# Two transformer blocks on one core: x by tiles, four panels in four banks, norm and gating in parts

**Profiler page.** One profiled execution on the slowest core, in us unless ns is written; L12 is line 12 of the kernel. 1 busy time (PEld: TensorE's weight loads), 2 busy tenths in 40 slices (PEclk: granted clock), 3 DMA queues, 4 the chain that ended last, 5 costly groups with the idle time before them and its releaser, 6 DMA issues.

```text
span 1527.4 us, 21116 instructions
## 1 busy us (share of the span) xinstructions
PE 1444.7 (95%) x9170; PEld 1132.2 (74%) x9170; DVE 798.7 (52%) x1085; ACT 484.5 (32%) x715; POOL 150.9 (10%) x139
## 2 busy tenths in 40 slices
PE   5999999999997999998999999999988999998995
PEld 3677676877766888876878787887876877776784
DVE  5364463645538754534465556555336234566654
ACT  4321222314134343223431221323242232663331
POOL 1120110202011020000200000000140011003012
PEclk9999999999998999999999999999898999999998
DMA  4110101112014224320244524222121323111222
GB/s 157 58 56 29 54 32 42 60 40 70 30 60 148 87 94 152 131 77 15 96 166 163 182 97 165 97 103 97 69 83 56 104 86 107 70 70 55 96 87 80
DMA packets 37579, 134.32 MB, mean 88 GB/s; under 512 B 4046, under 2 KB 5710, under 8 KB 36463
## 3 DMA queue, kind: packets, MB, share of 16 engines
q1 hardware_dynamic: 31392, 112.21, 20.8%
q0 software_dynamic: 1440, 13.63, 2.4%
q10 hardware_dynamic: 4654, 7.13, 1.4%
HBM read 130.86 MB, written 2.10 MB: 87 GB/s over the span
## 4 chain that ended last, share of the span: by engine, by line
PE 66%; issue 15%; DVE 9%; DMA 4%; ACT 4%; POOL 1%; ACTq 0%; POOLq 0%; DVEq 0%
PE bank L361 64%; DMA w_raw<-panels 4%; PE bank L364 1%; DVE w_lo L1241 1%; ACT w_hi L773 1%; POOL acc L1092 1%; ACT scores L773 1%; DVE P L1241 1%; DMA xT<-x 1%; DVE tmp L1241 1%; ACT L773 1%; DVE opA_lo L1249 1%; POOL tmp L1092 0%; DVE P L1249 0%; DVE ada_sum L1249 0%
## 5 line engine op out<-in xcount | busy, mean ns | idle before, releaser
L361 PE MATMUL bank<-opA_hi,w_hi 128*128 128x512 f32 x1104 | 463.2, 420 | 34.4 <-DVE opA_lo L1249 18.3
L1241 DVE TENSOR_TENSOR w_lo<-w_raw,w_hi 128x1024 fp32r<-128x1024 f32 x210 | 261.4, 1246 | 389.8 <-ACT w_hi L773 389.8
L361 PE MATMUL bank<-opA_lo,w_hi 128*128 128x512 f32 x1104 | 441.3, 400 | 0.0
L361 PE MATMUL bank<-opA_hi,w_lo 128*128 128x512 f32 x1104 | 441.0, 399 | 0.0
L773 ACT ACTIVATE w_hi<-w_raw 128x1024 fp32r<-128x1024 f32 x210 | 221.9, 1057 | 452.6 <-DMA w_raw<-panels 449.2
L361 PEld LDWEIGHTS bank<-opA_hi,w_hi 128*128 128x128 f32 x1104 | 210.1, 190 | 99.1 <-issue 37.0
L361 PEld LDWEIGHTS bank<-opA_hi,w_lo 128*128 128x128 f32 x1104 | 210.4, 191 | 51.3
L361 PEld LDWEIGHTS bank<-opA_lo,w_hi 128*128 128x128 f32 x1104 | 210.8, 191 | 45.4 <-issue 2.7
L361 PE MATMUL bank<-opB_hi,w_hi 128*128 128x512 f32 x448 | 179.9, 402 | 4.6 <-DVE xT L1241 4.5
L361 PE MATMUL bank<-opB_hi,w_lo 128*128 128x512 f32 x448 | 178.6, 399 | 0.0
L361 PE MATMUL bank<-opB_lo,w_hi 128*128 128x512 f32 x448 | 178.5, 398 | 0.0
(11 more groups left out here) (277 smaller groups left out, 1434.6 us busy)
## 6 DMA issues: line engine op xcount, KB each, us to landing
w_raw<-panels SPq DMA_DIRECT2D x210, 512.0 KB, 3.4
ada_w<-ada POOLq DMA_DIRECT2D x8, 1536.0 KB, 7.4
xT<-x ACTq DMA_DIRECT2D x1, 2048.0 KB, 11.9
out<-xT SPq DMA_DIRECT2D x8, 256.0 KB, 2.1
xT<-x POOLq DMA_DIRECT2D x2, 512.0 KB, 10.1
xT<-x ACTq DMA_DIRECT2D x2, 512.0 KB, 12.2
memT<-mem ACTq DMA_DIRECT2D x1, 1024.0 KB, 14.2
mats<-mat ACTq DMA_DIRECT2D x1, 672.0 KB, 8.6
```

Source lines behind the costliest of these rows:

```text
L361: return pe.matmul(o, lhsT, rhs, start=start, stop=stop, skip_group_check=True)
L1241: return ve.tensor_tensor(o, a, b, op)
```

**Timings so far.**

- time, median of 3 runs: 1533.34 us (1530.22 to 1534.18)
- the profiled execution's own time: 1528.75 us
- its span: 1527.4 us
- TensorE matmul busy: 1444.7 us (95%), 9170 instructions
- VectorE busy: 798.7 us (52%)
- ScalarE busy: 484.5 us (32%)
- GpSimd busy: 150.9 us (10%)
- mean granted TensorE clock: 0.979 of full speed
- moved by DMA: 134.32 MB, mean 88 GB/s

**Task.**

```python
def first_block(x, mem, ...):
    h = rms_norm(x, norm_mix)
    p = h @ w_in                                  # 15 panels "rw", then convolution and gates
    p_rw = p_rw + (token_shift(p_rw) - p_rw) * mu_shift
    ...                                           # RWKV-7 scan, short convolution, gates, projection
    x = x + merged @ w_out_mix
    x = x + memory_cross_attention(rms_norm(x, norm_xattn), rms_norm(mem, norm_mem), w_q, w_kv, w_xo)
    x = x + jnp.square(jax.nn.relu(rms_norm(x, norm_mlp) @ w_up)) @ w_down
    return rms_norm(x, norm_final)

def second_block(x, c, ...):
    ada = (silu(c) @ w_ada + b_ada)[:, None, :]
    shift, scale, gate = jnp.split(ada, 3, axis=-1)
    h = _rms(x, g_pre) * (1.0 + scale) + shift
    q, k, v, z_a, u_b, v_b, z_b, g_logits = split(h @ w_in)
    y_a = _swa_with_sinks(rope(q), rope(k), v, sinks) * silu(z_a)
    vn = layernorm(gelu(v_b), ln_g, ln_b)         # by chunks of 128 tokens and 4 groups
    y_b = gelu(u_b) * (causal(w_s) @ vn + b_s) * silu(z_b)
    merged = sigmoid(g_a) * (y_a @ w_proj_a) + sigmoid(g_b) * (y_b @ w_proj_b)
    return x + gate * _rms(merged @ w_out, g_post)
```

**Patch.** x is loaded as eight transfers of one tile over three queues, with the matrices and the small weights later; the first panel is split in two halves; the first four panels have banks 0, 1, 6 and 7; all squares of x are summed on VectorE, and the mean is multiplied two steps into the third panel. The 24 columns of `ada` move from ahead of `down3` to `qkv`, in three parts, and the first two panels of `qkv` are multiplied step by step in turn. The scaling of x by the final norm moves to the panels `ub`. The layer norm of the gating is placed in three parts between the steps of panels. Pairs of semaphores are merged into one.

```diff
+    def pair(self):
+        self.begin(self.i)
+        self.begin(self.i + 1)
+        for k in range(KT):
+            self.step(self.i, k)
+            self.step(self.i + 1, k)
+        self.leave()
+        self.leave()
...
+    def bank_of(i):
+        return (0, 1, 6, 7)[i] if i < RW_ALONE else i % 2
...
# TensorE
         def begin(i):
-            pe.wait_ge(lo_made, i + 1)
-            if i >= 2:
+            pe.wait_ge(lo_made, made(i) if i else 1)
+            if i >= RW_ALONE:
                 pe.wait_ge(left[i % 2], left_before(i))
...
-        p.multiply()
-        pe.wait_ge(sum_v, 4)
-        pe.wait_ge(summed, 2)
-        mm(bank[7][:, :], mat("mean"), P[:, XSQ, :], True, False)
-        mm(bank[7][:, :], mat("mean"), P[:, XSQ + 5, :], False, True).then_inc(mean_done, 1)
-        p.leave()
-        p.steps((RW_ALONE - 1) * KT)
+        p.steps(2 * KT + 2)
+        pe.wait_ge(mats_here, 16)
+        pe.wait_ge(sum_v, KT - 1)
+        mm(bank[4][:, :], mat("mean"), P[:, XSQ, :]).then_inc(mean_done, 1)
+        p.steps((RW_ALONE - 2) * KT - 2)
...
-        p.to("down3")
+        p.to("qkv")
+        def ada_columns(part):
+            for c in range(KT * part, KT * (part + 1)):
+                ins = mm(bank[2 + part][:, c:c + 1], ada_sum[:, c * NP:(c + 1) * NP], mat("mean")[:, 0:1])
+            ins.then_inc(ada_mm, 1)
         pe.wait_ge(ada_step, KT)
-        for c in range(24):
-            ins = mm(bank[6][:, c:c + 1], ada_sum[:, c * NP:(c + 1) * NP], mat("mean")[:, 0:1])
-        ins.then_inc(ada_mm, 1)
-        p.to("qkv")
+        ada_columns(1)
         token_sums(acc, bank[7])
         pe.wait_ge(summed2, KT)
         token_sums(acc2, bank[6])
+        ada_columns(0)
         token_spread(rstd, bank[5], 1)
-        p.multiply()
+        ada_columns(2)
+        p.pair()
         token_spread(r1, bank[6], 2)
-        p.leave()
...
# ScalarE
-        load(const_in, vecs[:, :], vec_in)
-        load(const_in, mats[:, :], mat_in)
-        for q in (0, 2):
-            load(x_here[q], xT[:, 2 * q:2 * q + 2, :], tiled(x_in)[:, 2 * q:2 * q + 2, :])
-        load(lora_in_s, ...)                       # four loads
-        ac.wait_ge(const_in, 32)
+        load(vecs_here, vecs[:, :], vec_in)
+        for k in (0, 2, 5):
+            load(x_here[k], xT[:, k, :], x_in[k * NP:(k + 1) * NP, :])
...
+        ac.wait_ge(raw_here[0], 16)
+        for h in range(2):
+            d = slice(h * KT // 2, (h + 1) * KT // 2)
+            act(w_hi[0][:, d, :], w_raw[0][:, d, :], ACT.Copy).then_inc(hi_made, 1)
+            if h == 0:
+                ac.wait_ge(vecs_here, 16)
+            x_hi(h)
+        for k in range(2, KT - 1):
+            x_hi(k)
+        high(1)
+        x_hi(KT - 1)
+        for k in range(4):
+            x_square(k)
+        high(2)
+        for k in range(4, KT):
+            x_square(k)
+        high(3)
+        root(rstd[:, :], 1)
+        high(4)
...
# GpSimd
+        for k in (3, 6):
+            load(x_here[k], xT[:, k, :], x_in[k * NP:(k + 1) * NP, :])
...
+        for k in (5, 6, 7):
+            gp.wait_ge(x_here[k], 16)
+        load(mats_here, mats[:, :], mat_in)
+        load(lora_in_s, ...)                       # the same four loads
...
# VectorE
+        for h in range(2):
+            d = slice(h * KT // 2, (h + 1) * KT // 2)
+            ve.wait_ge(hi_made, h + 1)
+            tt(w_lo[0][:, d, :], w_raw[0][:, d, :], w_hi[0][:, d, :].bitcast(F32), ALU.subtract).then_inc(lo_made, 1)
+            x_lo(h)
+        for k in range(2, KT - 1):
+            x_lo(k)
+        low(1)
+        x_lo(KT - 1)
+        for k in range(1, 5):
+            x_sum(k)
+        low(2)
+        for k in range(5, KT):
+            x_sum(k)
+        low(3)
+        inv_root(rstd[:, :], bank[4][:, :], 1)
+        normed(0)
+        low(4)
+        mixed(0)
+        normed(1)
...
-        p.multiply()
+        ada_columns(2, 3)
+        ve.wait_ge(ada_cols, 5)
+        tt(gate2, adac[:, 16:24], vecs[:, COL["g_post"]:COL["g_post"] + 8], ALU.mult).then_inc(ada_cols, 1)
         token_wide(r1c, r1)
-        ve.wait_ge(tok_spread, 2)
-        for k in range(KT):
-            stt(xT[:, k, :], xT[:, k, :], vec("norm_final", k), bank[6][:, :], ALU.mult, ALU.mult)
-        p.leave()
...
+        ve.wait_ge(ws_mm, 1)
+        tt(wst[:, :, :], ..., wide("causal", 4), ALU.mult).then_inc(ws_done, 1)
+        p.steps(F2_COPY)                           # 6
         for n in range(4):
             ve.bn_stats(...); ve.bn_aggr(...)
         ts(mv[:, :, 1:2], ...)
+        p.steps(F2_NORM)                           # 8
         ve.wait_ge(root_done, 5)
         ve.reciprocal(mv[:, :, 1:2], mv[:, :, 1:2]).then_inc(bn_step, 1)
         ...
-        ve.wait_ge(ws_mm, 1)
-        tt(wst[:, :, :], ..., wide("causal", 4), ALU.mult).then_inc(ws_done, 1)
-        p.steps(F2_MID)
+        p.steps(F2_MID - F2_COPY - F2_NORM)
...
# SyncE
             sy.dma_start(w_raw[i % W]..., panels[i, :, :]).then_inc(raw_here[i % W], 16)
+            if i == 0:
+                for k in (1, 4, 7):
+                    sy.dma_start(xT[:, k, :], x_in[k * NP:(k + 1) * NP, :]).then_inc(x_here[k], 16)
```

More of the change, by code:

```diff
@@ L116 @@
 F2_MAX, F2_SOFTMAX, F2_OUT, F2_LAST = 8, 10, 3, 14
+F2_COPY, F2_NORM = 6, 8
 F2_MID = 16 * KT - 2 - 4 * (F2_MAX + F2_SOFTMAX + F2_OUT) - F2_LAST
@@ L141, in leave, with past @@
         self.i, self.k = self.i + 1, 0
+    def past(self, i):
+        self.i = i
+    def pair(self):
[6 more added lines that the diff above has]
+        self.leave()
     def to(self, name):
@@ L282, in build @@
     sem = nc.alloc_semaphore
-    const_in, lora_in_s, x_again, mem_here, ada_rows = (sem("constants_here"), sem("lora_here"), sem("x_here_again"),
-                                                        sem("mem_here"), [sem(f"ada_rows{n}") for n in range(2)])
-    x_here = [sem(f"x_here{q}") for q in range(4)]
+    vecs_here, mats_here, lora_in_s, x_again, mem_here, ada_rows = (
+        sem("vectors_here"), sem("matrices_here"), sem("lora_here"), sem("x_here_again"), sem("mem_here"),
+        [sem(f"ada_rows{n}") for n in range(2)])
+    x_here = [sem(f"x_tile{k}_here") for k in range(KT)]
     pos_here, sink_here, gating_here, stored = (sem("positions_here"), sem("sinks_and_masks_here"),
@@ L292, in build, with made @@
     left = [sem(f"bank{j}_left") for j in range(2)]
+    def made(i):
+        return i + 2
+    def bank_of(i):
+        return (0, 1, 6, 7)[i] if i < RW_ALONE else i % 2
     def left_before(i):
-        return i // 2
+        return i // 2 if i >= RW_ALONE + 2 else 1
     def left_after(i):
@@ L315, in build @@
         sem("head_columns_spread"))
[L316 to L321, removed]
+    bp_done, ar2_done, vcopy_done, state_zero = (sem("b_product_and_scaled"), sem("r_decayed"), sem("v_copied"),
+                                                 sem("state_zeroed"))
+    ar_done, b2_done, kp_done, b3_done, bo1_done = (
+        sem("a_decayed_and_normed"), sem("b_normed"), sem("k_gain_and_made"), sem("k_scaled"), sem("bonus_in"))
+    ab_mm, x_made, abt_done, xt_mm, xt_done, bo_mm, bo3_done = (
+        sem("ab_multiplied"), sem("x_masked_and_started"), sem("abt_copied"), sem("x_turned"), sem("xt_start"),
         sem("bonus_summed"), sem("bonus_made"))
@@ L376, in step @@
                 pe.wait_ge(op_lo, OPERAND[NEEDS[name]] + k + 1)
+            if i == 0 and k == KT // 2:
+                pe.wait_ge(lo_made, made(0))
             if name == "kv" and m == 0:
@@ L380, in step @@
             n = N_MEM if name == "kv" else S
-            o = bank[2 + j if two and k >= KT // 2 else j][:, 0:n]
+            o = bank[2 + j if two and k >= KT // 2 else bank_of(i)][:, 0:n]
             first, end = k % (KT // 2 if two else KT) == 0, (k + 1) % (KT // 2 if two else KT) == 0
@@ L452, in tensor_program @@
         pe.wait_ge(lora_act, 3)
+        for j in range(2):
+            pe.wait_ge(left[j], 2)
         out_gate(0)
@@ L484, in tensor_program @@
             p.steps(F_AB)
-            pe.wait_ge(ar1_done, f + 1)
+            pe.wait_ge(ar_done, 2 * f + 2)
             pe.wait_ge(b2_done, f + 1)
@@ L493, in tensor_program @@
             p.steps(F_X)
-            pe.wait_ge(x2_done, f + 1)
+            pe.wait_ge(x_made, 2 * f + 2)
             for c in range(NC):
@@ L602, in tensor_program @@
             p.steps(F_TAIL)
-            pe.wait_ge(y3_done, f + 1)
+            pe.wait_ge(yc_done, 2 * f + 2)
             head_columns(ysq, bank[3])
@@ L615, in tensor_program @@
         p.multiply()
-        pe.wait_ge(summed, 2 + KT)
+        pe.wait_ge(summed, KT)
         mean(acc, S)
@@ L764, in tensor_program @@
         p.to(None)
-        pe.wait_ge(summed, 2 + 4 * KT)
+        pe.wait_ge(summed, 4 * KT)
         token_sums(acc, bank[7])
@@ L861, in head_root, with x_hi, x_square @@
             act(head_cols, head_cols, ACT.Sqrt).then_inc(col_root, 1)
-        high(0)
-        for k in range(KT):
```

(131 more changed lines are left out.)

53 lines of the change are left out of this document (22 added, 31 removed).

**Estimate beforehand.** TensorE, 95% busy, was taken to bound the kernel; savings of 14 (start), 10 (`down3`), 1.5 (`qkv`) and 8 us (gating) sum to 33.5 us, so about 1500 us, range 1492 to 1511.

**Effect.** Change in run time: -2.2%.

The changed kernel takes 1498.26 us (median of 4 runs, 1496.22 to 1500.95) against 1532.76 us for the kernel before on the same chip (4 runs). The ratio is 0.9778, 95% interval 0.9757 to 0.9799: 34.5 us less, with an interval of about 31 to 37 us. The profiled executions lie 32.5 us apart (1528.75 and 1496.22 us).

What follows compares the result with a forecast made beforehand.

Steps and rivals of the forecast that it cites:

- main mechanism: Whole kernel: TensorE bounds it, 95% busy, so a gap counts only where TensorE stands or runs at the lower granted clock.
- Start: Start of the kernel: first matmul at 7 to 9 us, four panels ending near 33.5 us instead of 47.4, 14 us saved.
- Columns ahead of `down3`: Before `down3`: without the 24 columns, the panel behind them would end near 1088.5 instead of 1098.85, 10 us saved.
- `qkv`: At `qkv`: column parts of 2.7 us each go into waits, paired panels help; third panel 1.5 us earlier relative to `down3`'s end.
- Gating: At the gating: splitting the norm removes a 5.9 us wait and about 2 us of slow panel, 8 us saved.
- Little is given back: Behind the changed places: later work is TensorE's own, so little of the gain is lost again; no size given.
- The way to the other side: Whole kernel: granted clock averaging 0.95 instead of 0.979 brings back some 45 us, giving 1545 us; slower had chance 0.03.

**Why the prediction came true in total, and which of its terms did not.**

The prediction was 1500 us, as a sum of 14 us at the start, 10 us at `down3`, 1.5 us at `qkv` and 8 us at the gating, with "little given back" later. The time was 1498.26 us, 34.5 us less than before. The main mechanism was right: TensorE is busy for 95% of the span, and closing the places where it stood or ran at the lower clock shortened the span. The sum of 33.5 us matched partly by chance: in the two profiles the stretches that the change touched, with the end of the span that they hand on to, are 28.4 us shorter, and the rest, 4.1 us of the profiles' 32.5 us and 6 us of the medians' 34.5 us, came from a source for which it had no term.

- **Start: forecast 14 us, 13.4 us in the traces.** The first matmul went from 14.92 to 8.11 us (7 to 9 us forecast), and the four panels ended at 34.06 us (33.5 us forecast). The new start alone, all else as before, gave 13.3 us at this point. Both the loads and the place of the mean count. With the matrices ahead of x again and waited for, the end of the four panels came 3.3 us later; with the mean of the squares right behind the first panel again, 8.0 us later, 5.45 us of it a stand and the rest about the lower clock behind it. These two are not shares of the 13.4 us: before, GpSimd added two of the squares, and the stand was 3.38 us. The tiles of x, the halves of the first panel and the four banks were not undone singly.
- **Columns ahead of `down3`: forecast 10 us, 10.1 us in the traces**, of which 8.1 us are the columns themselves; TensorE ran most of them at the lower clock, and part of the panel behind them.
- **`qkv`: forecast 1.5 us earlier; 0.2 us in the two profiles** (28.51 to 28.33 us from the end of `down3` to the third panel). Up to the first product it became 3.7 us longer (10.48 to 14.18 us), since the second part of the columns stood ahead of the spread and the third ahead of the product, and since TensorE ran longer at the lower clock: the kernel with the new start alone, whose columns stand ahead of `down3` too, took 11.75 us there, at 13.7 us of lower clock in this stage against 10.2 us before and 17.1 us in the changed kernel. Put back ahead of `down3`, the columns made `qkv` 1.7 to 2.95 us shorter; 2 to 4 us had been forecast. From the first product to the third panel it became 3.9 us shorter (18.03 to 14.15 us). Multiplying the first two panels in turn is 1.6 us of that (one behind the other again, they took 15.71 us). Of the other 2.3 us, 1.8 us answer to waits in the traces: before, TensorE waited 0.47 us twice for a tile, 0.80 us for the columns of the first norm and 0.54 us for a bank whose copy stood on VectorE behind the scaling of x by the final norm; with the panels one behind the other again, one wait of 0.48 us for a tile was left. The prediction left the last two of the four out. The balance depends on the clock: between two kernels that differ in `qkv` as before and after do and both ran 13.7 us at the lower clock there, it is 2.7 us (29.78 and 27.08 us), more than forecast.
- **Gating: forecast 8 us, measured 6.3 us. This step failed in size.** The wait of 5.9 us vanished as forecast, and the product came 6.35 us earlier between the two profiles. With the norm in one piece again the product came 7.0 us later and the end 6.3 us later. What the forecast left out are two new waits of TensorE, 1.15 us for GpSimd's share of the norm (the program waits for it ahead of the product, and its last work ended 0.1 us before) and 1.06 us for a low part behind it. Without the first, the product would have come some 7.5 to 8.1 us earlier, an estimate from these rows, so the wait and the slow panel were sized about right.
- **"Little is given back" was too generous.** The stretch behind the gating's product became 1.6 us longer between the two profiles (120.70 to 122.27 us), and TensorE has a new wait of 1.1 us for a low part that stands on VectorE behind the gating's last work. With the norm in one piece again this stretch took 121.60 us, so 0.7 us is shown to come from splitting the norm.

The main cause of the outcome is thus shown. Gaps of TensorE were closed, with the slow matmuls behind them: 13.3 us at the start, 7.2 to 8.4 us net by the columns' move, 6.3 us at the gating and 1.6 us by the two panels in turn, each by a kernel in which it alone was put back or done, 28.4 to 29.6 us together. The other 2.3 us at `qkv` come on top in the traces, but no kernel brought them back alone, and between the two profiles 6.9 us more of lower clock at `qkv` took about as much away (28.51 against 29.78 us with the old order of work, 27.08 against 28.33 us with the new one). The other 3 to 6 us of the measured 34.5 us are not shown to come from the change. In the profiles 4.1 us lie between 47 and 1083 us, where only semaphores were merged and renamed, and eight profiles of kernels that share this stretch take these times for it, from the first decay product (the end of the start) to the last matmul of `up3`:

| kernel | stretch, us | of it at granted clock 0.5, us |
|---|---|---|
| changed | 1031.13 | 13.7 |
| changed, mean behind the first panel | 1034.62 | 13.7 |
| changed, qkv panels one behind the other | 1035.23 | 20.5 |
| before | 1035.26 | 20.5 |
| changed, gating in one piece | 1035.42 | 17.1 |
| new start alone | 1036.03 | 23.9 |
| changed, columns ahead of `down3` | 1041.25 | 40.9 |
| changed, matrices ahead of x | 1045.85 | 51.2 |

All rows but "before" have the merged semaphores, and their times lie on both sides of its 1035.26 us, so the merging alone does not explain the 4.1 us. The lower clock goes with the longer stretch (37.5 us more of it between the first and the last row, 14.7 us more time), and some of the jitter, 3.5 us in the first two rows, is not explained by it. The Trainium skill, TensorE: Matmul & The Clock Gate, § "What's actually happening", says of the ramp at a kernel's start that one and the same kernel meets a different number of slow matmuls from run to run; these rows show such variation, 13.7 to 51.2 us at the lower clock, in the middle of the program too, in a stretch that eight kernels share. The profiled execution of the changed kernel was the shortest of the eight here. Whether a shift of the program against the clock makes such stretches rarer in the changed kernel, whose four runs had a mean granted clock of 0.984 to 0.986 against 0.975 to 0.980 before, was not tried and stays open.

The way to the other side that the prediction named, a lower granted clock on average, did not happen: the mean rose from 0.979 to 0.985 between the two profiles.

**What to carry to other kernels.**

Where TensorE is the bound, add up the places where it stands together with the matmuls at the lower clock behind each; a stand of 5.45 us cost 8.0 us here. Work that is moved into another engine's wait is free only as long as the wait: of three equal parts the first ran while GpSimd finished a sum, and the other two, of 3.55 and 3.41 us, went into waits of 1.39 and 2.47 us and took back 1.7 to 2.95 us of 10.1 us. And an engine that was not waited for before can end last afterwards: with VectorE's wait closed, GpSimd's share of the norm held TensorE for 1.15 us. When a total comes out as forecast, cut both traces at common instructions before believing the terms: here the stretches of the terms gave 28.4 us of a forecast of 33.5 us, and the total agreed because of time that belongs to none of them.

**What was not expected of the hardware.**

The block of 24 columns took 8.09 us before and 5.89 us in the kernel with the new start alone, where the granted clock fell later within the block. The scan ran 30.7 us at granted clock 0.50 in two of the eight profiled executions, with TensorE 10.00 of 10 us busy in a window of it; in four others the clock was down there for 3.4 us, in two not at all. One kernel's four runs spread from 1498.65 to 1513.36 us, at mean granted clocks of 0.987 to 0.974, so differences under 5 us were read from stretches of the traces and not from medians.
